# Encoder layer with 32 experts: weight transfers of whole 8 KB rows, two to a step of matmuls

### Which function is being tuned?

```python
hdn = xb @ w1[e] + b1[e]
h_glu = jnp.minimum(hdn[:, :D_FF], SWIGLU_LIMIT)
h_lin = jnp.clip(hdn[:, D_FF:], -SWIGLU_LIMIT, SWIGLU_LIMIT)
act = h_glu * jax.nn.sigmoid(SWIGLU_ALPHA * h_glu) * (h_lin + 1.0)
return act @ w2[e] + b2[e]
```

### What was edited?

**Transfers.** A transfer still moves 1 MB into one slot, but of one expert alone, and each of its 128 rows is 8 KB in one piece. For the first layer (`UP`) it is a chunk of 128 rows of `w1` with all 2048 columns. For the second (`DOWN`) partition `p` gets rows `8p + 2c` and `8p + 2c + 1` of `w2`, which lie side by side in memory. Before, each slot got 256 rows of 4 KB.

**Steps.** PE works on a step of two units, one of each expert: eight matmuls. `s_mm` counts steps, 12 to a pair, and SP waits for the step that held the slot, so two slots come free together. An UP step fills four banks (0 to 3), so GLU and LIN of a pair end together.

**Rows of w2.** Chunk `q` of the hidden units is now units `8p + q`, so `chunk_of` takes every eighth column in the transposes of `hid` and of `b1_rows`.

**Order.** Per pair: UP of n, then DOWN of n-1. Combines of pair n-2 and the linear transposes of n-1 go between UP steps, the GLU transposes between DOWN steps; ACT's and DVE's lists follow. The last combines of pair 14 use banks 7, 0, 1 and 2.

```diff
-    w2_v = w2.rearrange("e (c p) n -> e c p n", p=P)
+    w2_v = w2.rearrange("e (p c r) n -> e c p (r n)", p=P, r=ROWS)
...
+        out += [(n, UP, c) for c in range(C)] + [(n - 1, DOWN, c) for c in range(C // ROWS)]
+    return out + [(PAIRS - 1, DOWN, c) for c in range(C // ROWS)]
...
+        def chunk_of(ap, c):
+
+            return ap[:, c // C * D:(c // C + 1) * D].rearrange("p (q c) -> p c q", c=C)[:, c % C]
...
+            for i, (n, kind, c, k) in enumerate(UNITS):
                 slot = unit_slot(i)[0]
                 if i >= SLOTS:
-                    sp.wait_ge(s_mm, i - SLOTS + 1)
+                    sp.wait_ge(s_mm, (i - SLOTS) // 2 + 1)
...
-                sp.dma_start(ring[:, slot].rearrange("p (e n) -> p e n", e=2),
-                             weight(2 * n, 2, g, c).rearrange("e p n -> p e n")).then_inc(full[slot], 16)
+                sp.dma_start(ring[:, slot], weight(2 * n + k, kind, c)).then_inc(full[slot], 16)
...
+                for slot, count in filled_slots:
+                    pe.wait_ge(full[slot], count)
+                first = isinstance(n, int) and n == 0
+                if kind == UP and c == 0 and not first:
+                    pe.wait_ge(s_evg, n)
+                    pe.wait_ge(s_evl, n)
...
+                for part in range(4):
+                    chunk, bank = (c, part) if kind == UP else (ROWS * c + part // 2, 4 + part % 2)
+                    for k, (slot, count) in enumerate(filled_slots):
                         at = slice(k * BLK, (k + 1) * BLK)
-                        last = mm(ps[at, 2 * g + b, :], x[:, c, at], ring[:, slot, k * D + b * CW:k * D + (b + 1) * CW],
+                        last = mm(ps[at, bank, :], x[:, chunk, at], ring[:, slot, part * CW:(part + 1) * CW],
...
-                    d = (4 * hf + c) * P
-                    last = tr(ps[:, 6, c * P:(c + 1) * P], hid[:, 0, d:d + P], ident)
+                    last = tr(ps[:, 6, c * P:(c + 1) * P], chunk_of(hid[:, GLU], 4 * hf + c), ident)
...
             for n in range(PAIRS):
                 for c in range(C):
-                    unit(n, GLU, c)
+                    step(n, UP, c)
                     if n == 0 and c < PIECES:
                         bias_sums(c)
+                    if n > 1 and c < PIECES:
+                        combine(n - 2, c, (n - 2) % 3)
+                    if n > 0 and c in (2, 3):
+                        transpose_linear(n - 1, c - 2)
+                    if n + 1 < PAIRS and c in (4, 5):
+                        gather(n + 1, c - 4)
...
+            for c in range(STEPS[DOWN]):
+                step(PAIRS - 1, DOWN, c)
+                if c < 2:
+                    for piece in (2 * c, 2 * c + 1):
+                        combine(PAIRS - 2, piece, (PAIRS - 2) % 3, last_bank(PAIRS - 2, piece))
```

More of the change, by code:

```diff
@@ L70, with step_order @@
 CONV_PARTS = [(CV, 0), (CV, 1), (CG, 0), (CG, 1), (CV, 2), (CG, 2), (CV, 3), (CG, 3)]
-GLU, LIN, OUT = range(3)
-def weight_order():
-    out = [(0, GLU, c) for c in range(C)] + [(0, LIN, c) for c in range(C)]
-    for n in range(1, PAIRS):
[L80 to L88, removed]
+GLU, LIN = range(2)
+UP, DOWN = range(2)
+ROWS = 2
+STEPS = (C, C // ROWS)
+def step_order():
+    out = [(0, UP, c) for c in range(C)]
+    for n in range(1, PAIRS):
+        out += [(n, UP, c) for c in range(C)] + [(n - 1, DOWN, c) for c in range(C // ROWS)]
+    return out + [(PAIRS - 1, DOWN, c) for c in range(C // ROWS)]
+STEP = {step: i for i, step in enumerate(step_order())}
+UNITS = [(n, kind, c, k) for n, kind, c in STEP for k in range(2)]
 FIRST = [15, 6, 7, 8, 9, 10, 11, 0, 1, 12, 13, 14, 5, 3, 2, 4]
@@ L475, in evacuate_glu @@
             def evacuate_glu(n):
[L476 removed]
+                act.wait_ge(s_mm, done(n, UP, C - 1))
                 if not (isinstance(n, int) and n == 0):
@@ L883, in _ @@
                     choose(n + 1, experts(n + 1), (0, 0))
-                if n > 0:
-                    for hf in (0, 1):
-                        activate(n - 1, experts(n - 1), hf)
+                for piece in range(PIECES):
+                    if n > 1:
+                        if n == 2:
+                            dve.wait_ge(s_biased, piece + 1)
+                        else:
+                            dve.wait_ge(s_sum, PIECES * (n - 3) + piece + 1)
+                        add_up(n - 2, piece)
+                    if n > 0 and piece >= 2:
+                        activate(n - 1, experts(n - 1), piece - 2)
                 for hf in (0, 1):
@@ L1308, in _ @@
-            for c in range(C):
-                unit(PAIRS - 2, OUT, c)
-                if c in (1, 3):
-                    transpose_linear(PAIRS - 1, c // 2)
-            for c in range(C):
-                unit(PAIRS - 1, OUT, c)
-                if c < PIECES:
-                    combine(PAIRS - 2, c, (PAIRS - 2) % 3)
+                    if n == 1 and c < 2:
+                        transpose_glu(0, c)
+                    if n > 1 and c < PIECES:
+                        combine(n - 2, c, (n - 2) % 3)
```

163 lines of the change are left out of this document (67 added, 96 removed).

### What does the profiler show before the change?

How to read it: one execution, slowest core, us unless ns; L and a number is a source line. 1 busy time by engine, 2 the same in 40 slices (tenths; PEclk the granted TensorE clock), 3 DMA queues, 4 the chain that set the end, 5 groups by cost and what they waited for, 6 DMA issues and landing times.

```text
span 1181.7 us, 13056 instructions
## 1 busy us (share of the span) xinstructions
PE 1075.3 (91%) x5548; PEld 436.7 (37%) x5548; DVE 302.3 (26%) x694; ACT 134.2 (11%) x203; POOL 2.9 (0%) x12
## 2 busy tenths in 40 slices
PE   5998897999999989898989898999999988989877
PEld 5885756343333332232323232323232323232222
DVE  1985522321312121212121212121212021211212
ACT  3011311021010101010101010101010000101001
POOL 0000000000000000000000000000000000000000
PEclk9998995999999999999999999999999999999999
DMA  9952452899999999999999999999999999999994
GB/s 333 331 179 73 149 182 83 284 408 394 409 406 409 403 409 405 411 410 408 407 409 408 409 409 409 409 409 409 409 409 409 409 409 408 409 409 409 409 410 184
DMA packets 116625, 426.94 MB, mean 361 GB/s; under 512 B 7664, under 2 KB 7828, under 8 KB 116532
## 3 DMA queue, kind: packets, MB, share of 16 engines
q1 hardware_dynamic: 114994, 424.03, 91.5%
q10 hardware_dynamic: 1570, 2.03, 0.5%
HBM read 424.99 MB, written 1.05 MB: 361 GB/s over the span
## 4 chain that ended last, share of the span: by engine, by line
PE 51%; DMA 46%; DVE 1%; ACT 1%; issue 1%; SPq 0%; DVEq 0%
DMA ring<-in_w 45%; PE ps L1218 28%; PE ps L974 5%; PE ps L1188 5%; PE ps L960 2%; PE ps L1261 2%; PE ps L1062 2%; PE ps L970 1%; DMA ring<-in_w_in 1%; PE ps L1235 1%; PE ps L1246 1%; PE ps L1017 1%; PE ps L1272 0%; PE ps L1196 0%; PE ps L1142 0%
## 5 line engine op out<-in xcount | busy, mean ns | idle before, releaser
L1218 PE MATMUL ps<-ring,xg 128*64 128x512 f32 x2112 | 504.9, 605 | 52.2 <-DMA ring<-in_w 51.0
L1218 PEld LDWEIGHTS ps<-ring,xg 128*64 128x64 f32 x2112 | 131.6, 136 | 382.3 <-DMA ring<-in_w 192.4
L1218 PE MATMUL ps<-ring,aT 128*64 128x512 f32 x960 | 225.5, 601 | 18.3 <-DMA ring<-in_w 17.4
L1218 PEld LDWEIGHTS ps<-ring,aT 128*64 128x64 f32 x960 | 61.2, 136 | 141.0 <-issue 85.5
L864 DVE TENSOR_TENSOR h<-h,ps 128x512 f32<-128x512 f32 x64 | 44.0, 688 | 247.5 <-PE ps L1261 247.5
L822 DVE TENSOR_TENSOR pre<-ps,b1T 128x256 f32<-128x256 f32 x64 | 24.2, 420 | 213.7 <-PE ps L1235 213.7
L1188 PEld LDWEIGHTS ps<-sel,n 128*128 128x128 f32 x512 | 62.8, 200 | 27.7 <-issue 25.4
L1261 PE MATMUL ps<-y,gsel 128*128 128x512 f32 x128 | 71.2, 642 | 0.7 <-ACT y L539 0.7
L841 DVE TENSOR_TENSOR gs<-glu,sig 128x512 f32<-128x512 f32 x32 | 20.8, 688 | 198.9 <-ACT sig L498 198.8
L1188 PE MATMUL ps<-sel,n 128*128 128x128 f32 x512 | 69.1, 291 | 2.7 <-DVE selg L812 1.9
L974 PE MATMUL ps<-nT,ring 128*128 128x256 f32 x256 | 58.1, 387 | 0.0
(11 more groups left out here) (196 smaller groups left out, 440.5 us busy)
## 6 DMA issues: line engine op xcount, KB each, us to landing
ring<-in_w SPq DMA_DIRECT2D x384, 1024.0 KB, 18.6
ring<-in_w_in SPq DMA_DIRECT2D x14, 1024.0 KB, 15.4
ring<-in_w_out SPq DMA_DIRECT2D x4, 1024.0 KB, 8.4
h<-in_x SPq DMA_DIRECT2D x2, 512.0 KB, 6.1
wrow<-in_norm_w ACTq DMA_DIRECT2D x1, 512.0 KB, 5.5
wrow<-in_final_w ACTq DMA_DIRECT2D x1, 512.0 KB, 3.7
out<-h SPq DMA_DIRECT2D x1, 512.0 KB, 2.7
out<-h SPq DMA_DIRECT2D x2, 256.0 KB, 2.5
```

The costliest lines, as they stand in the source:

```text
L1218: last = mm(ps[at, 2 * g + b, :], x[:, c, at], ring[:, slot, k * D + b * CW:k * D + (b + 1) * CW], start=(c == 0), stop=(c == C - 1))
```

### How fast was the old version?

| | |
|---|---|
| median of three runs | 1184.85 us (1182.41 to 1187.93) |
| the profiled execution, its time | 1183.34 us |
| its span, first to last instruction | 1181.7 us |
| PE busy | 1075.3 us, 91% |
| weight loads of PE (PEld) | 436.7 us, 37% |
| DVE busy | 302.3 us, 26% |
| ACT busy | 134.2 us, 11% |
| bytes read from memory | 424.99 MB, 361 GB/s over the span |
| first unit's matmuls begin | 207.25 us |
| weight units | 384 transfers of 1 MB |

### What was predicted before the run?

Weight transfers were taken to bound the kernel, PE having 7.3 us of room in a pair. Span 1181.7 - 29.4 + 0.8 + 2.0 = 1155.1 us, plus 1.6 and 1.5 for the median: 1158 us, range 1150 to 1178.

### Faster or slower?

The edit saved 2.4% of the run time.

The changed kernel takes 1157.19 us (median of 4 runs, 1154.07 to 1159.15), beside 1186.38 us of the kernel before in 4 runs: ratio 0.9757, 95% interval 0.9722 to 0.9791. The forecast was 1158 us, in a range of 1150 to 1178. The profiled execution, the slowest of the four, took 1159.15 us with a span of 1157.3.

A forecast was written before the change was run, and what follows sets the result against it.

The forecast's parts named there:

- The bound: Expert stage: weight transfers set the pace, 61.4 us a pair against PE's 54.1; a unit goes from 2.559 to 2.48 us.
- The price of a row: Weight transfers: each row costs a fixed 9.6 to 10.3 ns on one of 16 engines, read from 2 and 4 KB rows.
- -29.4 us for 368 units: Weight transfers after the front stage: 8 KB rows save 0.080 us per unit, 28.2 to 30.2 us, taken as 29.4.
- First step, +0.8: Start of expert stage: first refill issued 1.7 us later, part of it won back; +0 to +1.7 us, taken as +0.8.
- Gathers and combines are only moved: PE's order within pairs: moving gathers and combines adds no time.
- This room hides it: Ring of 16 slots: almost nine free or landed hide paired slot returns and a 2.5 us stall at the second pair.
- Last step, +2.0: End of stage: eight matmuls after the last landing, +1.7 us, and pair 14's combines, +0.3; between +1 and +4.
- Two slots at a time: Ring refills: giving two slots back together takes one of almost nine free or landed slots, hidden, no time added.
- Strided transposes: A pair's 16 transposes load every eighth column: 0 to 4.5 us per pair, taken as 1, hidden, 0 in the sum.
- the slower rival: Strided transpose loads of 0.48 us above 0.14 or more make PE the bound; about 1213 us at five times; chance 0.06.
- The median: From span to time: profiled execution 1.6 us above its span, median of runs another 1.5 above, 1155.1 to 1158 us.
- 7.3 units in flight: Ring: a unit lands 18.6 us after issue, so at 2.56 us each 7.3 units occupy the 16 slots.

The follow-up runs named there:

- the probe: Program with weight transfers alone, no computation, rows of 1 to 32 KB: 607.69 us; a megabyte took 2.558 us at 4 KB, 2.479 at 8 KB.
- Early tables: Changed kernel with DVE choosing pair 1's tokens ahead of pair 0's bias sums: 1150.77 and 1149.09 us, ratios 0.9721 and 0.972.
- the split: Early tables kernel with the very last step's two units in 4 KB rows of both experts, awaited one by one: 1149.14 us, ratio 0.9722.
- four at a time: Early tables kernel with 344 of 384 units in 2 MB transfers of 16 KB rows, slots freed four at a time: 1149.04 us, ratio 0.9724.
- 8 to 16 KB: Early tables kernel with the split and 16 KB rows only from unit 56 to the 33rd from the end: 1143.26 and 1144.11 us.
- under the new steps: Changed kernel with 4 KB rows of both experts again, order, two-unit steps and strided transposes kept: 1186.72 us, ratio 1.0031.
- a third of them: Changed kernel with the second layer's weights back in 4 KB rows and transposes not strided: 1164.14 us, ratio 0.983.

### Why was the prediction right, and where not?

- **The bound.** Right: transfers bound the stage before and after, at 2.559 and 2.48 us per unit. (The reading of the slices is off at two places: before the change slice 9 has 394 GB/s, and slice 39 four tenths.)
- **The price of a row.** Right: 9.6 to 10.3 ns were read from two lengths, 9.5 ns measured on six. The Trainium skill ("DMA: Bandwidth & Descriptors", Why small descriptors are slow) puts a packet's fixed cost at about 3 cycles, by the prediction's estimate 3.5 ns and 1177 us in all; neither the rates nor the time agree.
- **-29.4 us for 368 units.** 1.4 us too much: measured 368 x 0.076 = 28.0. The sum took 0.080 for every unit. The undisturbed difference is 0.079, as the probe shows, but the means differ by less: before the change the mean (2.570) is 0.011 above the undisturbed figure (2.559), after it 0.014 (2.494 against 2.48).
- **First step, +0.8.** The first refill came 1.7 us later, as forecast; the rest of the stage, where some was to come back, gave back nothing: +1.7, the upper end of the stated term.
- **What stalled there.** Behind this small miss stands the step that failed, "Gathers and combines are only moved". In the new order pair 1's gather stands right behind pair 0's fifth step, while DVE writes its tables only after the last bias sum and the list of extra blocks: they are ready at 233.9 us where PE could start at 230.8. Before the change they were ready at 227.1 and the gather began at 235.69. PE waits 3.14 us, then runs the gather at a lower granted clock, and with the wait for ACT's copies (2.24 us at 252.95, forecast 2.5) the transfers run dry from 240 to 260 us: 20 x (1 - 334/421) = 4.1 us lost. "This room hides it" had no place for two stalls so close behind the late first refill. The loss doesn't show in the balance because other stretches won as much: from 213 to 235 us 1.7 us are lost instead of 3.4 (388 of 421 GB/s against 346 of 409); slice 9 wins about 1.1 (394 before, 422 after); the stretch from the first refill to 213 us wins 1.2, being 0.7 us long instead of 2.4; the end, where the transfers run out, wins 0.6 (see the last section); 235 to 240 us loses 0.3. That the balance comes to 0.0 is luck. Early tables then won 0.4%, 5.4 us of the expert stage.
- **Last step, +2.0.** The size was right (+1.9), the reason only in part. Its term of 1.7 us, eight matmuls after the last slot instead of four, stands in the rows, because the stretch begins at the first load of a step instead of a unit. It is no wait that earlier data would shorten: 0.36 us is all that PE waited there, and the split won nothing. By then PE's own steps, 5.5 us apart with their combines, had made it as late as the data.
- **Two slots at a time.** Hidden in the middle. At 240 to 260 us no run tells its share from that of PE's stalls; with early tables and two at a time 1.1 us are lost there, with four at a time 4.8.
- **Strided transposes.** Right: 0 in the sum. 1 us per pair was taken, 0.75 measured (one of two groups of loads: 0.188; the other 0.193). The Trainium skill ("Advanced Engine Details and Errata", SBUF Cachelines) foretold a penalty for an element in each new 16-byte line; the load agrees in sign, by a third of its time and not several times it, so the slower rival (from 0.48 us on) was far off.
- **The median.** 1155.1 of span was forecast, 1157.3 came. The median lies 0.1 us under that span, where 3.1 were added: two misses of some 2 and 3 us that cancel, by luck. The forecast also had no term for the front stage, where the changed kernel's other runs seem to win 2 to 4 us by the estimate above; no run shows why.

### What carries over to other kernels?

Where transfers bound a stage, read the price of a row from two stretches with rows of unlike length, and lengthen the rows as long as the halved price is worth its cost: here 4 to 8 KB gave 28.0 us, 8 to 16 KB another 11 in the expert stage, of which 4 to 5 went again in the front stage, where `n2` had to be laid out anew. But each larger piece gives slots back in larger lots, so keep small lots where PE stalls for another reason (the first pairs) and at the end. And when work is moved in one engine's list, look up in the others' lists when its input is written: the moved gather cost 5.4 us, by what early tables won back, more than the first and the last step together (1.7 and 1.9). Compare such stretches at the same place of a stage, not at the same time of the span: two runs of one kernel reached it 7 us apart.

### What was not expected of the hardware?

- From issue to landing a unit took 18.6 us with rows of 4 KB and 18.5 with them under the new steps, 22.2 with a third of them, 26.7 with rows of 8 KB. With 4 KB that is 18.5 / 2.57 x 256, some 1840 rows in flight; with 8 KB it is 26.7 / 2.48, 10.8 of 16 slots, some 1380 rows. So the prediction's 7.3 units in flight were not what the slots left free, since the same steps and slots hold more of them in longer rows. That looks like a limit that goes by rows, though not like one fixed number of rows; no run tested it.
- The granted clock can fall behind a wait of a few us: the gather took 3.57 instead of 2.05 us behind 3.14 idle, with 0.73 granted from 235 to 240 us. It doesn't always: the step at 252.95 took 3.65 behind 2.24 idle, and with early tables the same step took 5.35 behind the same 2.24.
- The last transfers fade out. In the changed kernel the DMA share is 0.51 from 1135 to 1140 us, while the last unit was still on its way: as a reading of that share, some of the 16 engines are done before others. 5 x 0.49 is 2.5 us in this stretch alone. It isn't new: from 1130 to 1141.45 us the changed kernel moves 261 GB/s, 11.45 x (1 - 261/421) = 4.4 us lost; before the change 1150 to 1160 us has 394 GB/s and 1160 to 1167.77 us 168, 0.4 + 4.6 = 5.0 us. No kernel here addressed it.
